# Other SBUF addresses for the activations that TensorE reads: chunk distances of 1,216, 1,152, 1,088 and 1,024 bytes, some of them begun 64 bytes later

## The chip, the cores and the metric

The kernel runs on one core of a Trainium2 chip, as one program and one launch. The metric is the device time of an execution in microseconds (us); lower is better. Before the change it is 2256.78 us, the median of 3 runs (2256.52 to 2257.42).

## The reference: what is computed

One inference step of a decoder trunk with two layers, for 256 prompt tokens and 32 sample tokens (288 together) of width 1024, in float32. Cut to what matters, a layer is:

```python
h = rmsnorm(x, ln1); z = h @ w_in                 # 1024 -> 7168
u, v, bg, cg, xin, ga, gb = split(z)
ya = chunk_gmlp(gelu(u), rmsnorm(gelu(v), ln_v), w_s, b_s) @ w_a
yb = (bg * short_conv(cg * xin)) @ w_b
x = x + (sigmoid(ga) * ya + sigmoid(gb) * yb) @ w_o
x = x + peer(rmsnorm(x, ln2), w_q, k1, k2, u_tab, v_tab)
x = x + sigmoid(rmsnorm(x, ln3) @ w_pg) * (pe @ w_ple)

def peer(xb, ...):                                # 16384 experts of one neuron, 8 heads, top 16
    eid, g = route(xb @ w_q, k1, k2)              # which experts, with which share
    a = gelu(xb . u_tab[eid])
    return sum(g * a * v_tab[eid])
```

## The kernel before

**Precision.** Each float32 matrix product is made of three passes with the type float32r. An operand is split into an upper part (`w_hi`, `h_hi`, `b_hi`; written by ScalarE) and a lower part, what is left of it (`w_lo`, `h_lo`, `b_lo`; a subtraction on VectorE or GpSimd). TensorE adds upper times upper, upper times lower and lower times upper into PSUM. `with_upper` (L1428, L1429) and `with_lower` (L1433) do this for one chunk of 128 features. In these dense products the weights are the stationary operand, in 128 x 128 tiles, and the activations the moving one, with 288 or 256 columns.

**Order of the work.** The weights come as a stream of tiles of 128 x 1024 (512 KB), called units, four to a quad. A unit is loaded by SyncE's queue into `raw`, split, and used by 24 matmuls: 16 with the upper weights, then 8 with the lower ones (`all_chunks`). Each layer goes through:

- the dense products for 288 tokens: the input projection, `w_a`, `w_b`, `w_o`, `w_q`, and later the small embedding and the gate. Their activations are `h_hi`/`h_lo` or `b_hi`/`b_lo`. `b` serves most of the input projection (hence second projection operand), `w_b`, `w_q` and the gate; `h` the rest.
- the expert dots, called the U stage: 128 units for the 256 prompt tokens (`fine_segment` and `mixing_quad`), 256 columns each. The prompt's activations are `prompt_hi` and `prompt_lo`, 8 chunks each. These are views of the bytes of `h_hi` and `h_lo`. In its second part (`mixing_quad`) small float16 matmuls (L1622, L1623) go between the units and turn the routing into a matrix `mat` of shares.
- the expert sums, called the V stage: 128 units (`expert_unit`), 12 matmuls each. Here the rows of the expert table are the moving operand (512 columns) and the activations of `mat` the stationary one. They lie, in upper and lower part, in the first 4 places of `prompt_hi` and `prompt_lo` (`mat_upper` on ScalarE, L679, and `mat_lower` on VectorE, L1217). The very first unit of a layer takes `m_first` instead.

The order is written out by hand, for each engine its own program, with semaphores between them. TensorE waits for the split weights (`hi`, `lo`, and halves of them) and for freed PSUM banks (`evac`).

**Addresses.** Tensors are laid out one behind the other in each partition of SBUF. From the kernel's declarations, in bytes from the partition's start:

| tensor | base | base modulo 512 | modulo 128 | from chunk to chunk |
|---|---|---|---|---|
| `w_hi`, `w_lo` | 32,896 and 41,088 | 128 | 0 | 512 (stationary), 2,048 (moving, V) |
| `h_hi`, `h_lo` | 49,280 and 58,496 | 128 | 0 | 1,152 |
| the same as `prompt_hi`, `prompt_lo` | the same | 128 | 0 | 1,024 |
| `b_hi`, `b_lo` | 163,424 and 172,640 | 96 | 96 | 1,152 |
| `m_first` | 219,744 | 96 | 96 | 512 from one token tile to the next |

A chunk of 288 float32 numbers has 1,152 bytes, one of 256 has 1,024.

Of the kernel before, what the change touches and what calls it, by code (L numbers as in the profile page):

```python
# [4 lines left out]
P = 128  # L5
DEPTH = 2
D = 1024
C = D // P
SEQ, DEC_B, DEC_S = 256, 8, 4
DEC = DEC_B * DEC_S  # L10
T = SEQ + DEC
# [55 lines left out]
F32 = mybir.dt.float32  # L67
F32R = mybir.dt.float32r
# [3 lines left out]
ACT = mybir.ActivationFunctionType  # L72
# [4 lines left out]
def hybrid_trunk(nc, stream, u_rows, x_in, pe_in, conv_in, gains_in, ws_in, ws_blk_in, bias_in, keys_in,  # L77
                 y_out, conv_out, v_out):
    ctx = ExitStack()
    with ctx:  # L80
        def sb(name, shape, dt, where=ctx):
            return where.enter_context(nc.sbuf_tensor(name, shape, dt))

        def sem(name):
            return ctx.enter_context(nc.semaphore(name))
# [5 lines left out]
        h_hi = sb("h_hi", [P, C, T], F32R)  # L91
        h_lo = sb("h_lo", [P, C, T], F32R)
# [17 lines left out]
        front = ExitStack()  # L110
        x = sb("x", [P, C, T], F32, front)
        z = sb("z", [P, 7 * C, T], F32, front)
        t_op = sb("t_op", [P, C, T], F32, front)
        b_hi = sb("b_hi", [P, C, T], F32R, front)
        b_lo = sb("b_lo", [P, C, T], F32R, front)
        ext = sb("ext", [P, C, EXT], F32, front)
        root = sb("root", [P, T], F32, front)
        mixer = ExitStack()
# [19 lines left out]
        mat = sb("mat", [P, KEYS, SEQ], F32)  # L138
        ring2 = sb("ring2", [P, 2, D], F32)
        opening = ExitStack()  # L140
        m_first = sb("m_first", [P, 2, SEQ], F32R, opening)
# [6 lines left out]
        rows = sb("rows", [P, 2, PICKS], U32)  # L148
# [2 lines left out]
        act_s = sb("act_s", [P, PICKS], F32)  # L151
        total = sb("total", [P, BLOCKS], F32)

        prompt_hi = h_hi[:, :, :].rearrange("p c t -> p (c t)")[:, 0:C * SEQ].rearrange("p (c t) -> p c t", c=C)
        prompt_lo = h_lo[:, :, :].rearrange("p c t -> p (c t)")[:, 0:C * SEQ].rearrange("p (c t) -> p c t", c=C)
        copies = ring2[:, 0, :].rearrange("p (c k) -> p c k", c=C)
        hots = [hot_a, hot_b]
        ring = [ring2[:, 0, :], ring2[:, 1, :], ring_c[:, :]]
# [85 lines left out]
        m_hi = sem("m_hi")  # L244
# [27 lines left out]
        def unit_ap(tensor, k):  # L272
            return tensor[:, bass.ds(k, 1), :].rearrange("p o n -> p (o n)")
# [168 lines left out]
        def _(act):  # L442
# [19 lines left out]
            for L in range(DEPTH):  # L462
# [48 lines left out]
                def upper(dst, src, scale=1.0):  # L511
                    act.activation(dst, src, ACT.Copy, scale=scale).then_inc(op_hi, 1)
# [118 lines left out]
                for c in range(C):  # L631
                    step(Q_Q + 1 + c // 4, c % 4)
                    act.wait_ge(t_ok, L * T_OPS + (3 * C + c + 1))
                    upper(prompt_hi[:, c, :], t_op[:, c, 0:SEQ])
                for b in range(PER_BLOCK):
                    a = act.activation(copies[:, :, b * DEC:b * DEC + DEC], t_op[:, :, SEQ:T], ACT.Copy)
                a.then_inc(copies_ok, 1)
# [38 lines left out]
                    act.activation(ps[:, j, 0:SEQ], ps[:, j, 0:SEQ], ACT.Gelu_apprx_tanh).then_inc(au_ok, 1)  # L676

                def mat_upper(e, j):
                    act.activation(prompt_hi[:, j, :], unit_ap(mat, e), ACT.Copy).then_inc(m_hi, 1)  # L679

                def rest_of_ones(u, j):
                    if j == 2:
# [148 lines left out]
        def _(dve):  # L831
# [29 lines left out]
            for L in range(DEPTH):  # L861
# [185 lines left out]
                for c in range(C):  # L1047
                    evacuate(Q_Q + 1 + c // 4, c % 4, z[:, 4 + c, :], root[:, :])
                    normalised(2, c, x)
                    ahead(Q_Q + 1 + c // 4, c % 4)  # L1050
                    dve.wait_ge(op_hi, L * PREPS + (6 * C + c + 1))
                    dve.tensor_tensor(prompt_lo[:, c, :], t_op[:, c, 0:SEQ], prompt_hi[:, c, :].bitcast(F32),
                                      ALU.subtract).then_inc(op_lo, 1)
                for j in range(4):
                    evacuate(Q_Q + 3, j, z[:, 12 + j, :], root[:, :])
# [158 lines left out]

                def mat_lower(e, j):
                    dve.wait_ge(m_hi, L * KEYS + e + 1)
                    dve.tensor_tensor(prompt_lo[:, j, :], unit_ap(mat, e), prompt_hi[:, j, :].bitcast(F32),  # L1217
                                      ALU.subtract).then_inc(m_lo, 1)

                dve.wait_ge(m_hi, L * KEYS + 1)  # L1220
# [186 lines left out]
        def _(pe):  # L1407
# [13 lines left out]
            for L in range(DEPTH):  # L1421
# [3 lines left out]
                def with_upper(out, j, col, rhs_hi, rhs_lo, first):  # L1425

                    wh = w_hi[:, j % 2, col:col + P]
                    pe.matmul(out, wh, rhs_hi, start=first, stop=False)  # L1428
                    pe.matmul(out, wh, rhs_lo, start=False, stop=False)  # L1429

                def with_lower(out, j, col, rhs_hi, last):

                    return pe.matmul(out, w_lo[:, j % 2, col:col + P], rhs_hi, start=False, stop=last)  # L1433
# [129 lines left out]
                for c in range(C):  # L1563
                    m = pe.transpose(ps[:, 4 + c // 4, c % 4 * P:c % 4 * P + P],
                                     copies[:, c, :], ident[:, :])
                m.then_inc(xs_ok, 1)
                pe.wait_ge(evac, e0 + (4 + 4 * (Q_Q + 4)))
                for r in range(BLOCKS):
# [3 lines left out]
                    for half in range(2):  # L1572
                        at = r % 2 * 2 * KEYS + half * KEYS
                        if r < S_BLOCKS:
                            for b in range(PER_BLOCK):
                                m = pe.matmul(ps[b * DEC:b * DEC + DEC, 6 + g % 2, at:at + KEYS],
                                              z[:, 2 * (r * PER_BLOCK + b) + half, SEQ:T], keys[:, half, :],
                                              start=True, stop=True)
# [8 lines left out]
                def fine_segment(first, quads):  # L1587

                    pe.sem_inc(passed, 1)
                    with pe.Fori(first, first + quads) as i:  # L1590
                        for j in range(4):
                            out = ps[:, j, 0:SEQ]
                            pe.wait_ge(evac, e0 + i * 4 + (4 * Q_U + j + 1))
                            pe.wait_ge(hi, u0 + i * 4 + (4 * Q_U + j + 1))
                            for c in range(C):
                                with_upper(out, j, c * P, prompt_hi[:, c, :], prompt_lo[:, c, :], c == 0)
                            pe.wait_ge(lo_half, L * LOWS + i * 4 + (j + 1))
                            for c in range(C // 2):
                                m = with_lower(out, j, c * P, prompt_hi[:, c, :], False)
                            m.then_inc(mm_half, 1)  # L1600
                            pe.wait_ge(lo, u0 + i * 4 + (4 * Q_U + j + 1))
                            for c in range(C // 2, C):
                                m = with_lower(out, j, c * P, prompt_hi[:, c, :], c == C - 1)
                            m.then_inc(mm, 1)

                fine_segment(0, U_TOP + 1)
# [19 lines left out]
                def mixing_quad(i, group_behind):  # L1626

                    for j in range(4):
                        out = ps[:, j, 0:SEQ]
                        pe.wait_ge(evac, e0 + i * 4 + (4 * (Q_U + U_TOP + U_ONLY) + j + 1))  # L1630
                        pe.wait_ge(hi, u0 + i * 4 + (4 * (Q_U + U_TOP + U_ONLY) + j + 1))
                        for c in range(C):
                            with_upper(out, j, c * P, prompt_hi[:, c, :], prompt_lo[:, c, :], c == 0)
                            if group_behind[j] == c + 1:
                                group(i, j)
                        for c in range(C):
                            if c == 0:
                                pe.wait_ge(lo_half, L * LOWS + i * 4 + (N_FINE + j + 1))
                            if c == C // 2:
                                pe.wait_ge(lo, u0 + i * 4 + (4 * (Q_U + U_TOP + U_ONLY) + j + 1))  # L1640
                            m = with_lower(out, j, c * P, prompt_hi[:, c, :], c == C - 1)
                            if c == C - 1:
                                m.then_inc(mm, 1)
                            if group_behind[j] == C + c + 1:
                                group(i, j)
# [5 lines left out]
                def expert_unit(q, j, e, first=False, last=False):  # L1651

                    pe.wait_ge(m_lo, L * KEYS + e + 1)
                    for half in range(2):
                        if half == 0:
                            pe.wait_ge(v_lo, L * KEYS + e + 1)
                        else:
                            pe.wait_ge(lo, u0 + q * 4 + (j + 1))
                        for tile in range(TILES):
                            at = slice(tile * P, tile * P + P)  # L1660
                            m_up = m_first[:, 0, at] if first else prompt_hi[:, j, at]
                            m_low = m_first[:, 1, at] if first else prompt_lo[:, j, at]
                            out = ps[:, 4 + 2 * tile + half, :]
                            wh = w_hi[:, j % 2, half * 512:half * 512 + 512]
                            wl = w_lo[:, j % 2, half * 512:half * 512 + 512]
                            pe.matmul(out, m_up, wh, start=first, stop=False)  # L1666
                            pe.matmul(out, m_up, wl, start=False, stop=False)  # L1667
                            m = pe.matmul(out, m_low, wh, start=False, stop=last)  # L1668
                        if half == 0:
                            m.then_inc(v_half, 1)  # L1670
                    m.then_inc(mm, 1)
# [58 lines left out]
            for c in range(C):  # L1730
                pe.wait_ge(sq_ok, DEPTH * SQUARES + c + 1)
                m = pe.matmul(ps[:, 4, 0:T], ones[:, :], sq[:, c, :], start=(c == 0), stop=(c == C - 1))
# [83 lines left out]
```

## Time and profile before

| | |
|---|---|
| median of 3 runs | 2256.78 us |
| the profiled execution | 2256.85 us |
| its span, first to last instruction | 2255.1 us |
| TensorE matmuls busy | 2234.5 us (99% of the span), 15,792 |
| TensorE weight loads busy | 2101.2 us (93%) |
| VectorE busy | 1702.7 us (76%) |
| ScalarE busy | 1353.2 us (60%) |
| GpSimd busy | 855.3 us (38%) |
| mean DMA rate | 205 GB/s |

PE is TensorE's matmul side, PEld its weight load side, which runs beside it. Matmuls overlap in the pipeline: one of 256 columns is shown some 280 ns long though the next starts 120 ns after it. So the time of a stage follows from the distance between starts, that is, the length of a stretch over the number of matmuls in it, and not from the lengths. Differences between lengths still show where a matmul was held up.

### The profile page before, as it was taken

The numbers are of one execution on the slowest core, as the hardware profiler recorded it, in microseconds if no ns is written. First come the engines' busy times: TensorE is split into PE (matmuls) and PEld (weight loads), VectorE is DVE, ScalarE is ACT, GpSimd is POOL, SyncE is SP. The second block draws the span as 40 slices with busy tenths as digits, with TensorE's granted clock in tenths as the row PEclk, the third lists the DMA queues.
The fourth block names the chain that finished last, engine by engine and source line by source line (L and its number), as shares of the span: only waits on it lengthen the run. The fifth ranks groups of instructions, "written<-read, shape, count | busy, mean of one in ns | idle before, by whom it ended". The sixth has DMA issues, their size and how long they took to land.

```text
span 2255.1 us, 49289 instructions
## 1 busy us (share of the span) xinstructions
PE 2234.5 (99%) x15792; PEld 2101.2 (93%) x15792; DVE 1702.7 (76%) x3283; ACT 1353.2 (60%) x2705; POOL 855.3 (38%) x766
## 2 busy tenths in 40 slices
PE   8999999999999999999999999999999999999998
PEld 8999999999999888888999999999999998888887
DVE  6556769965888788788874567699578888887887
ACT  6544545567777655555764545555677775555555
POOL 3100108888777222121031001188877771211110
PEclk9999999999999999999999999999999999999999
DMA  6444454555444788788554445455554448887873
GB/s 222 161 142 168 169 172 162 183 178 185 151 156 158 251 312 313 278 306 296 173 188 163 141 167 185 140 184 182 181 177 152 155 158 282 305 325 268 306 276 138
DMA packets 127141, 462.94 MB, mean 205 GB/s; under 512 B 14704, under 2 KB 14864, under 8 KB 126288
## 3 DMA queue, kind: packets, MB, share of 16 engines
q1 hardware_dynamic: 106416, 385.20, 47.4%
q0 software_dynamic: 20640, 76.68, 11.6%
q8 instruction: 44, 0.72, 0.1%
q14 instruction: 41, 0.34, 0.0%
HBM read 457.87 MB, written 3.95 MB: 205 GB/s over the span
## 4 chain that ended last, share of the span: by engine, by line
PE 97%; DVE 2%; issue 1%; ACT 0%; POOLq 0%; POOL 0%; DVEq 0%; ACTq 0%
PE ps L1428 21%; PE ps L1433 20%; PE ps L1429 20%; PE ps L1666 10%; PE ps L1668 10%; PE ps L1667 10%; PE ps L1622 1%; PE ps L1623 1%; PE ps L1581 1%; PE ps L1544 0%; DVE w_lo L867 0%; POOLq L316 0%; DVE h_lo L906 0%; PE ps L1546 0%; PE ps L1527 0%
## 5 line engine op out<-in xcount | busy, mean ns | idle before, releaser
L390 POOL TENSOR_TENSOR w_lo<-raw,w_hi 128x512 fp32r<-128x512 f32 x508 | 645.8, 1293 | 268.1 <-ACT w_hi L491 165.9
L1428 PE MATMUL ps<-h_hi,w_hi 128*128 128x256 f32 (+1 forms) x2592 | 661.5, 291 | 9.8 <-DVE h_lo L848 7.8
L1429 PE MATMUL ps<-h_lo,w_hi 128*128 128x256 f32 (+1 forms) x2592 | 649.7, 286 | 0.0
L1428 PEld LDWEIGHTS ps<-h_hi,w_hi 128*128 128x128 f32 x2592 | 494.4, 191 | 11.1 <-issue 8.9
L1429 PEld LDWEIGHTS ps<-h_lo,w_hi 128*128 128x128 f32 x2592 | 494.8, 191 | 0.2
L469 ACT ACTIVATE w_hi<-raw 128x1024 fp32r<-128x1024 f32 x334 | 351.5, 1052 | 190.9 <-PE ps L1433 190.0
L1236 DVE TENSOR_TENSOR w_lo<-raw,w_hi 128x512 fp32r<-128x512 f32 x504 | 347.6, 690 | 120.4 <-ACT w_hi L717 82.6
L867 DVE TENSOR_TENSOR w_lo<-raw,w_hi 128x1024 fp32r<-128x1024 f32 x208 | 256.5, 1233 | 186.6 <-ACT w_hi L469 185.6
L1666 PE MATMUL ps<-w_hi,h_hi 128*128 128x512 f32 x1016 | 395.2, 389 | 0.0
L1668 PE MATMUL ps<-w_hi,h_lo 128*128 128x512 f32 x1016 | 395.2, 389 | 0.0
L1667 PE MATMUL ps<-w_lo,h_hi 128*128 128x512 f32 x1016 | 395.2, 389 | 0.0
L1433 PE MATMUL ps<-h_hi,w_lo 128*128 128x256 f32 (+1 forms) x2592 | 375.2, 286 | 0.0
L1433 PEld LDWEIGHTS ps<-h_hi,w_lo 128*128 128x128 f32 x2592 | 342.0, 191 | 0.1
L1428 PE MATMUL ps<-b_hi,w_hi 128*128 128x288 f32 x1152 | 313.2, 299 | 0.0
L1429 PE MATMUL ps<-b_lo,w_hi 128*128 128x288 f32 x1152 | 310.1, 295 | 0.0
L717 ACT ACTIVATE w_hi<-raw 128x512 fp32r<-128x512 f32 x248 | 156.9, 633 | 192.6 <-PE ps L1668 185.8
L1667 PEld LDWEIGHTS ps<-w_lo,h_hi 128*128 128x128 f32 x1016 | 190.7, 188 | 39.8
L1666 PEld LDWEIGHTS ps<-w_hi,h_hi 128*128 128x128 f32 x1016 | 190.7, 188 | 39.7
L1668 PEld LDWEIGHTS ps<-w_hi,h_lo 128*128 128x128 f32 x1016 | 190.7, 188 | 39.3
L1429 PEld LDWEIGHTS ps<-b_lo,w_hi 128*128 128x128 f32 x1152 | 217.6, 189 | 0.3
L1428 PEld LDWEIGHTS ps<-b_hi,w_hi 128*128 128x128 f32 x1152 | 216.6, 188 | 1.0
L720 ACT ACTIVATE w_hi<-raw 128x512 fp32r<-128x512 f32 x248 | 157.0, 633 | 91.3 <-PE ps L1668 91.2
(225 smaller groups left out, 2972.0 us busy)
## 6 DMA issues: line engine op xcount, KB each, us to landing
raw<-stream SPq DMA_DIRECT2D x730, 512.0 KB, 3.3
bias<-bias_in POOLq DMA_DIRECT2D x2, 1152.0 KB, 6.8
x_keep<-x POOLq DMA_DIRECT2D x2, 1152.0 KB, 5.4
x<-x_keep POOLq DMA_DIRECT2D x2, 1152.0 KB, 10.0
x<-x_in SPq DMA_DIRECT2D x4, 288.0 KB, 5.3
y_out<-t_op SPq DMA_DIRECT2D x4, 288.0 KB, 2.1
ws<-ws_in POOLq DMA_DIRECT2D x2, 512.0 KB, 4.1
ring<-u_rows,rows POOLq DMA_INDIRECT x44, 6.0
```

What stands on the lines that cost most here:

```text
L390: return pool.tensor_tensor(w_lo[:, k % 2, lo_col:hi_col], raw[:, k, lo_col:hi_col], w_hi[:, k % 2, lo_col:hi_col].bitcast(F32), ALU.subtract)
L469: act.activation(w_hi[:, j % 2, :], raw[:, j, :], ACT.Copy).then_inc(hi, 1)
L717: act.activation(w_hi[:, k % 2, 0:D // 2], raw[:, k, 0:D // 2], ACT.Copy).then_inc(v_hi, 1)
L720: act.activation(w_hi[:, k % 2, D // 2:D], raw[:, k, D // 2:D], ACT.Copy).then_inc(hi, 1)
L867: dve.tensor_tensor(w_lo[:, j % 2, :], raw[:, j, :], w_hi[:, j % 2, :].bitcast(F32), ALU.subtract).then_inc(lo, 1)
L1236: dve.tensor_tensor(w_lo[:, k % 2, at:at + D // 2], raw[:, k, at:at + D // 2], w_hi[:, k % 2, at:at + D // 2].bitcast(F32), ALU.subtract). ...
L1428: pe.matmul(out, wh, rhs_hi, start=first, stop=False)
L1429: pe.matmul(out, wh, rhs_lo, start=False, stop=False)
L1433: return pe.matmul(out, w_lo[:, j % 2, col:col + P], rhs_hi, start=False, stop=last)
L1666: pe.matmul(out, m_up, wh, start=first, stop=False)
L1667: pe.matmul(out, m_up, wl, start=False, stop=False)
L1668: m = pe.matmul(out, m_low, wh, start=False, stop=last)
```

## The change

Only addresses change. `b_hi` and `b_lo` are declared with 304 numbers to a chunk, of which 288 are used: the distance goes from 1,152 to 1,216 bytes. What lies behind `b_hi` moves up by 512 bytes (`b_lo`, to 173,152, 96 modulo 512) or by 1,024 (`ext`, `root`, `v_tok`, `ws`, `bias` and smaller ones). `h_hi` and `h_lo` themselves stay, and so does their use in the 288-column products.

The views for the prompt become lists, one for each layer, made by a new function `spaced` (start and distance in numbers of 4 bytes):

| operand | layer 0: start, distance in bytes | layer 1: start, distance |
|---|---|---|
| `prompt_hi`, `prompt_lo` (moving, U stage) | 64; 1,152 | 0; 1,088 |
| `mixed_hi` (stationary, V stage) | 64; 1,024 | 0; 1,024 |
| `mixed_lo` (stationary, V stage) | 64; 1,024 | 64; 1,024 |

No engine has an instruction more or less, none stands in another place, and no wait differs; only line numbers shift.

```diff
@@ -111,8 +111,8 @@
         x = sb("x", [P, C, T], F32, front)
         z = sb("z", [P, 7 * C, T], F32, front)
         t_op = sb("t_op", [P, C, T], F32, front)
-        b_hi = sb("b_hi", [P, C, T], F32R, front)
-        b_lo = sb("b_lo", [P, C, T], F32R, front)
+        b_hi = sb("b_hi", [P, C, 304], F32R, front)[:, :, 0:T]
+        b_lo = sb("b_lo", [P, C, 304], F32R, front)[:, :, 0:T]
         ext = sb("ext", [P, C, EXT], F32, front)
         root = sb("root", [P, T], F32, front)
         mixer = ExitStack()
@@ -151,8 +151,15 @@
         act_s = sb("act_s", [P, PICKS], F32)
         total = sb("total", [P, BLOCKS], F32)
 
-        prompt_hi = h_hi[:, :, :].rearrange("p c t -> p (c t)")[:, 0:C * SEQ].rearrange("p (c t) -> p c t", c=C)
-        prompt_lo = h_lo[:, :, :].rearrange("p c t -> p (c t)")[:, 0:C * SEQ].rearrange("p (c t) -> p c t", c=C)
+        def spaced(tensor, at, stride, n):
+
+            rows = tensor[:, :, :].rearrange("p c t -> p (c t)")
+            return [rows[:, at + k * stride:at + k * stride + SEQ] for k in range(n)]
+
+        prompt_hi = [spaced(h_hi, 16, 288, C), spaced(h_hi, 0, 272, C)]
+        prompt_lo = [spaced(h_lo, 16, 288, C), spaced(h_lo, 0, 272, C)]
+        mixed_hi = [spaced(h_hi, 16, 256, 4), spaced(h_hi, 0, 256, 4)]
+        mixed_lo = [spaced(h_lo, 16, 256, 4), spaced(h_lo, 16, 256, 4)]
         copies = ring2[:, 0, :].rearrange("p (c k) -> p c k", c=C)
         hots = [hot_a, hot_b]
         ring = [ring2[:, 0, :], ring2[:, 1, :], ring_c[:, :]]
@@ -631,7 +638,7 @@
                 for c in range(C):
                     step(Q_Q + 1 + c // 4, c % 4)
                     act.wait_ge(t_ok, L * T_OPS + (3 * C + c + 1))
-                    upper(prompt_hi[:, c, :], t_op[:, c, 0:SEQ])
+                    upper(prompt_hi[L][c], t_op[:, c, 0:SEQ])
                 for b in range(PER_BLOCK):
                     a = act.activation(copies[:, :, b * DEC:b * DEC + DEC], t_op[:, :, SEQ:T], ACT.Copy)
                 a.then_inc(copies_ok, 1)
@@ -676,7 +683,7 @@
                     act.activation(ps[:, j, 0:SEQ], ps[:, j, 0:SEQ], ACT.Gelu_apprx_tanh).then_inc(au_ok, 1)
 
                 def mat_upper(e, j):
-                    act.activation(prompt_hi[:, j, :], unit_ap(mat, e), ACT.Copy).then_inc(m_hi, 1)
+                    act.activation(mixed_hi[L][j], unit_ap(mat, e), ACT.Copy).then_inc(m_hi, 1)
 
                 def rest_of_ones(u, j):
                     if j == 2:
@@ -1049,7 +1056,7 @@
                     normalised(2, c, x)
                     ahead(Q_Q + 1 + c // 4, c % 4)
                     dve.wait_ge(op_hi, L * PREPS + (6 * C + c + 1))
-                    dve.tensor_tensor(prompt_lo[:, c, :], t_op[:, c, 0:SEQ], prompt_hi[:, c, :].bitcast(F32),
+                    dve.tensor_tensor(prompt_lo[L][c], t_op[:, c, 0:SEQ], prompt_hi[L][c].bitcast(F32),
                                       ALU.subtract).then_inc(op_lo, 1)
                 for j in range(4):
                     evacuate(Q_Q + 3, j, z[:, 12 + j, :], root[:, :])
@@ -1214,7 +1221,7 @@
 
                 def mat_lower(e, j):
                     dve.wait_ge(m_hi, L * KEYS + e + 1)
-                    dve.tensor_tensor(prompt_lo[:, j, :], unit_ap(mat, e), prompt_hi[:, j, :].bitcast(F32),
+                    dve.tensor_tensor(mixed_lo[L][j], unit_ap(mat, e), mixed_hi[L][j].bitcast(F32),
                                       ALU.subtract).then_inc(m_lo, 1)
 
                 dve.wait_ge(m_hi, L * KEYS + 1)
@@ -1593,14 +1600,14 @@
                             pe.wait_ge(evac, e0 + i * 4 + (4 * Q_U + j + 1))
                             pe.wait_ge(hi, u0 + i * 4 + (4 * Q_U + j + 1))
                             for c in range(C):
-                                with_upper(out, j, c * P, prompt_hi[:, c, :], prompt_lo[:, c, :], c == 0)
+                                with_upper(out, j, c * P, prompt_hi[L][c], prompt_lo[L][c], c == 0)
                             pe.wait_ge(lo_half, L * LOWS + i * 4 + (j + 1))
                             for c in range(C // 2):
-                                m = with_lower(out, j, c * P, prompt_hi[:, c, :], False)
+                                m = with_lower(out, j, c * P, prompt_hi[L][c], False)
                             m.then_inc(mm_half, 1)
                             pe.wait_ge(lo, u0 + i * 4 + (4 * Q_U + j + 1))
                             for c in range(C // 2, C):
-                                m = with_lower(out, j, c * P, prompt_hi[:, c, :], c == C - 1)
+                                m = with_lower(out, j, c * P, prompt_hi[L][c], c == C - 1)
                             m.then_inc(mm, 1)
 
                 fine_segment(0, U_TOP + 1)
@@ -1630,7 +1637,7 @@
                         pe.wait_ge(evac, e0 + i * 4 + (4 * (Q_U + U_TOP + U_ONLY) + j + 1))
                         pe.wait_ge(hi, u0 + i * 4 + (4 * (Q_U + U_TOP + U_ONLY) + j + 1))
                         for c in range(C):
-                            with_upper(out, j, c * P, prompt_hi[:, c, :], prompt_lo[:, c, :], c == 0)
+                            with_upper(out, j, c * P, prompt_hi[L][c], prompt_lo[L][c], c == 0)
                             if group_behind[j] == c + 1:
                                 group(i, j)
                         for c in range(C):
@@ -1638,7 +1645,7 @@
                                 pe.wait_ge(lo_half, L * LOWS + i * 4 + (N_FINE + j + 1))
                             if c == C // 2:
                                 pe.wait_ge(lo, u0 + i * 4 + (4 * (Q_U + U_TOP + U_ONLY) + j + 1))
-                            m = with_lower(out, j, c * P, prompt_hi[:, c, :], c == C - 1)
+                            m = with_lower(out, j, c * P, prompt_hi[L][c], c == C - 1)
                             if c == C - 1:
                                 m.then_inc(mm, 1)
                             if group_behind[j] == C + c + 1:
@@ -1658,8 +1665,8 @@
                             pe.wait_ge(lo, u0 + q * 4 + (j + 1))
                         for tile in range(TILES):
                             at = slice(tile * P, tile * P + P)
-                            m_up = m_first[:, 0, at] if first else prompt_hi[:, j, at]
-                            m_low = m_first[:, 1, at] if first else prompt_lo[:, j, at]
+                            m_up = m_first[:, 0, at] if first else mixed_hi[L][j][:, at]
+                            m_low = m_first[:, 1, at] if first else mixed_lo[L][j][:, at]
                             out = ps[:, 4 + 2 * tile + half, :]
                             wh = w_hi[:, j % 2, half * 512:half * 512 + 512]
                             wl = w_lo[:, j % 2, half * 512:half * 512 + 512]
```

## Rows read from the trace of the kernel before

**Rows 1.** The page: busy time by engine, then shares of the chain that ended last
```profile
PE 2234.5 (99%) x15792; PEld 2101.2 (93%) x15792; DVE 1702.7 (76%) x3283; ACT 1353.2 (60%) x2705; POOL 855.3 (38%) x766
PEclk9999999999999999999999999999999999999999
PE 97%; DVE 2%; issue 1%; ACT 0%; POOLq 0%; POOL 0%; DVEq 0%; ACTq 0%
```

**Rows 2.** Busy time by stretch: U, U with routing, V; layer 0
```profile
core 0: us, PE busy (x) PEld busy (x) DVE busy (x) ACT busy (x) POOL busy (x), PEclk, DMA share, GB/s
337.50:499.06 161.56, 161.56 (x1347) 161.41 (x1347) 134.15 (x533) 98.50 (x222) 138.76 (x109) 1.00 0.50 172
499.63:740.08 240.45, 240.13 (x2247) 237.06 (x2244) 186.51 (x265) 175.19 (x415) 185.62 (x147) 1.00 0.47 164
742.98:1088.45 345.47, 345.47 (x1526) 286.02 (x1525) 282.54 (x479) 199.85 (x383) 60.62 (x64) 1.00 0.84 291
```

**Rows 3.** TensorE's groups by line and shape: count, busy us, mean ns, idle before
```profile
L1428 PE MATMUL ps<-h_hi,w_hi 128*128 128x256 f32 x2048 | 511.5, 288 | 0.0
L1668 PE MATMUL ps<-w_hi,h_lo 128*128 128x512 f32 x1016 | 395.2, 389 | 0.0
L1428 PE MATMUL ps<-b_hi,w_hi 128*128 128x288 f32 x1152 | 313.2, 299 | 0.0
L1429 PE MATMUL ps<-b_lo,w_hi 128*128 128x288 f32 x1152 | 310.1, 295 | 0.0
L1433 PE MATMUL ps<-b_hi,w_lo 128*128 128x288 f32 x1152 | 179.3, 295 | 0.0
L1428 PE MATMUL ps<-h_hi,w_hi 128*128 128x288 f32 x544 | 149.9, 302 | 9.8 <-DVE h_lo L848 7.8 <-DVE h_lo L906 2.0
L1429 PE MATMUL ps<-h_lo,w_hi 128*128 128x288 f32 x544 | 148.7, 297 | 0.0
L1433 PE MATMUL ps<-h_hi,w_lo 128*128 128x288 f32 x544 | 87.1, 297 | 0.0
```

**Rows 4.** PE busy time by stretch: dense work on b, on h
```profile
149.22:200.22 51.00, 51.00 (x385) 1.00 0.46 162
200.22:225.78 25.56, 25.56 (x194) 1.00 0.48 165
```

**Rows 5.** V stage: matmuls on m_first in time order, then lengths min/median/max
```profile
740.84 0.39 PE L1667 MATMUL ps<-w_lo,m_first 128*128 128x512 f32 x1
741.07 0.40 PE L1668 MATMUL ps<-w_hi,m_first 128*128 128x512 f32 x1
...
743.17 0.40 PE L1668 MATMUL ps<-w_hi,m_first 128*128 128x512 f32 x1
L1667 PE MATMUL ps<-w_lo,m_first x4: 392/394/397, 740.8 to 742.9; 128*128 128x512 f32 x4
L1667 PE MATMUL ps<-w_lo,h_hi x294: 389/389/389, 800.1 to 999.3; 128*128 128x512 f32 x147
```

**Rows 6.** U stage: its last matmul alone, then that line's lengths min/median/max
```profile
L1433 PE MATMUL ps<-h_hi,w_lo 128*128 128x256 f32 x1 | 0.3, 279 | 0.0
L1433 PE MATMUL ps<-h_hi,w_lo x445: 279/283/283, 339.9 to 499.0; 128*128 128x256 f32 x149
```

**Rows 7.** Lengths of L1433's matmuls with 288 columns, on h, on b; L1217's
```profile
L1433 PE MATMUL ps<-h_hi,w_lo x59: 292/295/302, 202.7 to 225.4; 128*128 128x288 f32 x59
L1433 PE MATMUL ps<-b_hi,w_lo x124: 290/295/300, 151.9 to 200.0; 128*128 128x288 f32 x124
L1217 DVE TENSOR_TENSOR h_lo<-mat,h_hi x254: 414/418/426, 740.6 to 2198.1; 128x256 fp32r<-128x256 f32 x127
```

## The prediction

> **What bounds the kernel now.** I read the page first. In the part with the busy times TensorE is busy for 99% of the span, and the chain that ended last lies 97% on it [rows 1]. The granted clock is 9 tenths or more in all 40 slices and 1.00 in each stage that I ask for below, which is the level of 2.4 GHz, so no clock is left to win. The kernel ends when its 15,792 matmuls have gone through one after another, and the question of this change is only the distance from one matmul's start to the next (called the step here).
>
> The table by stages of the first layer comes next [rows 2]. In the first 161.56 us of the expert dots (the 256-column matmuls of the U stage) there are 56 units of 24, 1344 matmuls: a step of 161.56 / 1344 = 120.2 ns. The expert sums (the V stage) take 345.47 us for 127 units of 12, 1524 matmuls: 226.7 ns. (The counts in the rows are two or three higher, since matmuls that began before the stretch still run in it.) Nobody waits in these stages: no idle time stands before any matmul group there [rows 3]. The other engines have room: in V the busiest is VectorE with 282.54 of 345.47 us (82%), in U GpSimd with 138.76 of 161.56 us (86%).
>
> Now the surplus. At 2.4 GHz 256 columns last 106.7 ns, 288 last 120.0 and 512 last 213.3. So a step costs 13.5 ns over its columns in U and 13.4 in V. The dense stages with 288 columns give 51.00 us / 384 = 132.8 ns for b_hi and b_lo (surplus 12.8) and 25.56 / 192 = 133.1 ns for h_hi and h_lo (surplus 13.1) [rows 4]. The surplus is about 13 ns for every length, paid 14,300 times, some 190 us in all. It is the only thing that an address can change.
>
> Does it depend on addresses? Three rows say that a part of it does.
> - The matmuls that stream b are shorter than those that stream h, at the same width: 299 against 302 ns at L1428, 295 against 297 at L1429 and L1433 [rows 3]. The chunks of b begin 96 bytes past a multiple of 128, those of h on a multiple of 128. In whole steps the difference is only 0.3 ns (132.8 against 133.1).
> - One expert unit per layer takes its stationary operand from m_first, which begins 96 bytes past a multiple of 128, where h_hi begins on one. Its matmuls last 392 to 397 ns (median 394) where the others of that line last 389 [rows 5]. Its starts go from 740.84 to 743.17 us over ten steps, 233 ns each, against 226.7: +6.3 ns.
> - The last 256-column matmul of the U stage, which has no weight load going on beside it, lasts 279 ns; with one the median is 283 [rows 6]. So about 4 ns of the surplus come from the weight load's reads meeting the moving operand's reads.
>
> **The change, part by part.** No instruction is added, removed or moved on any queue, and no wait changes; only addresses do. On the moved operands ScalarE and VectorE write the same number of elements in one contiguous run. L1217's write takes 418 ns [rows 7] and VectorE has 18% of V free, so I cost these writes at nothing; were they 20% longer, 84 ns in a unit of 2,720 ns would still be hidden.
>
> Part 1, U stage, 6,144 matmuls (2,048 at L1428 [rows 3] and as many at L1429 and L1433). Before, each chunk begins at the same place modulo 512 (distance 1,024, base 128), and so do the weight chunks. After, layer 0 has a base 64 bytes further and distance 1,152, layer 1 the old base and distance 1,088, so the chunks walk through the positions modulo 512. The nearest row that walks is the 288-column work: h by 128 bytes (surplus 13.1), b by 128 from a shifted base (12.8 by steps, and 2 to 3 ns shorter in the matmuls themselves). Bounds: below, the meeting with the weight load goes altogether, -4 ns, 6,144 x 4 = -24.6 us. Above, each matmul becomes the worst that h shows: L1433 on h has 292 / 295 / 302 ns as least, median and most [rows 7], so +7 ns, +43 us. I take the nearest row for a changed moving address, b against h, between its 0.3 and its 2: -1.2 ns. Term: -7.4 us.
>
> Part 2, V stage. Here the moved operands are the stationary ones; the moving weights stay. In layer 0 all 1,524 weight loads (m_first aside) begin 64 bytes later; in layer 1 only those of h_lo, one in three, 508. So 2,032 loads. Bounds: below -4 ns each, -8.1 us; above the +6.3 ns of m_first, +12.8 us. All these bases stay multiples of 64 bytes, as h_hi's is, while m_first's is 32 past one; the row they are nearest to by that is the unchanged 226.7 ns. Term: 0.
>
> Part 3, b at 1,216 apart, 3,456 matmuls. The bases stay 32 bytes past a multiple of 64; only the order in which the chunks visit positions changes. L1433 on b has 290 / 295 / 300 ns [rows 7], so the bounds are -5 and +5 ns, -17 and +17 us, if each matmul became the best or the worst seen. The mean over many positions should be what the mean over the old ones is. Term: 0. The 288-column work on h keeps its addresses: 0.
>
> At one place the skill speaks against any effect at all. In the rows the step for 512 columns is 226.7 ns. The Trainium skill (TensorE: Matmul & The Clock Gate, "Wait — 56ns, not 53.3ns?") puts the distance of warm matmuls at the columns over 2.4 GHz plus about 2.5 ns, 215.8 ns for 512, and the same page ("Step-by-step: what each phase is for") says that moving operand and weights have independent read ports, so that loading steals nothing. This trace is 11 ns above the first and, with 279 against 283 ns, does not bear out the second. The skill's Advanced Engine Details and Errata ("SBUF Cachelines") counts in lines of 16 bytes; by that m_first would be placed as well as h_hi, and the 233 against 227 ns speaks against it.
>
> Sum, against the profiled execution's own 2256.85 us (span 2255.1 and 1.75 around it; the median of the runs is 2256.78, so nothing is lost between the two): 2256.85 - 7.4 + 0 + 0 = 2249.4 us.
>
> **The rivals.**
> Rival 1, nothing changes. What decides would be the place within 64 bytes, which U and V keep (multiples of 64 before and after) and b keeps too (32 past). For it: U and V, with one position, and h, with four positions modulo 512, all have the same surplus within 0.4 ns (13.5, 13.4, 13.1), which looks like one fixed price. Against it: 283 against 279 ns. Time 2256.8 us. The rule of independent ports in the Trainium skill's page on TensorE, cited above, would end here too.
>
> Rival 2, slower: the weight loads of the V stage. If what m_first pays is not for being 32 past a multiple of 64 but for not beginning on a multiple of 128, the layer 0 stationary operands (base 64 past one) pay it too, and h_lo in layer 1. Price 6.3 ns x 2,032 = +12.8 us: 2269.6 us, with layer 0's V stage 9.6 us longer and layer 1's 3.2. It decides as soon as the cost per load is over 3.6 ns (then it outweighs the 7.4 us of U). For it: it is the only row with a shifted stationary operand, and it shows +6.3 ns in both matmul length and step. If a shifted moving operand paid the like, U would add up to its +43 us. Against it: b's shifted moving operand pays nothing.
>
> Rival 3, a large gain: the walk through positions ends the meeting of the two reads in U, and the 64 bytes do in V: -24.6 - 8.1 = -32.7 us, 2224.2 us. For it: in U and V moving and stationary operand both begin at 128 modulo 512 in every single matmul, and the change ends that. Against it: h walks and has nearly the same surplus.
>
> **Chances and range.** Forecast (a small gain, 2240 to 2254): 0.34, of which 0.31 below the line of 0.2% (4.5 us, about what can be told from no change) and 0.03 within it. Rival 1: 0.24, of which 0.20 within, 0.02 on each side. Rival 2 and its extension to U: 0.33, of which 0.32 slower by over 0.2% and 0.01 within. Rival 3: 0.09. Faster 0.31 + 0.02 + 0.09 = 0.42; same 0.03 + 0.20 + 0.01 = 0.24; slower 0.02 + 0.32 = 0.34. The range for 8 in 10 goes from 2229 (leaving out most of rival 3) to 2284 (rival 2 with a little of its extension to U, +14 us); the likeliest case alone has 2240 to 2254.
>
> **What the profile after would show.** Forecast right: the U stage of each layer 3 to 4 us shorter, 256-column matmuls at about 282 instead of 283 ns and below, V still 226.7 ns a step. Rival 1: 120.2, 226.7 and 132.8 ns again, only the order of long and short matmuls inside a unit changed. Rival 2: V's step at about 233 ns in layer 0 and about 229 in layer 1, with h_lo's loads alone the dear ones there. Rival 3: steps near 116 ns. I would be wrong in kind if the two layers moved in opposite directions in U, if b moved by more than 5 us, or if an idle time before PE appeared.

## The result

The changed kernel takes 2262.98 us, the median of 11 runs (2262.55 to 2263.69), against 2256.94 us before in as many runs: a ratio of 1.0027, 95% interval 1.0019 to 1.0035. It is 6.0 us slower. The forecast was 7.4 us faster; 2263 lies within the range, but the sign was wrong.

The profile after says where it went, for nothing else moved. These are TensorE's busy times in stretches cut at the first matmul of a stage: U's first 56 units, U with routing, V; layer 0, then layer 1. The columns are those of [rows 4]. Layer 0 before is in [rows 2] (161.56, 240.45 and 345.47 us; those stretches begin 0.4 us ahead of the stages, which doesn't change the lengths). Layer 1 before:

```profile
1455.23:1616.73 161.50, 161.50 (x1348) 1.00 0.50 173
1617.30:1857.76 240.46, 239.72 (x2244) 1.00 0.48 163
1860.66:2206.10 345.44, 345.44 (x1526) 1.00 0.83 291
```

Both layers after:

```profile
337.57:495.93 158.36, 158.26 (x1348) 1.00 0.53 176
496.50:733.98 237.48, 236.73 (x2243) 1.00 0.50 165
736.88:1092.48 355.60, 355.60 (x1525) 1.00 0.84 283
1458.73:1618.09 159.36, 159.36 (x1347) 1.00 0.53 175
1618.66:1856.95 238.29, 237.53 (x2244) 1.00 0.50 165
1859.85:2212.05 352.20, 352.20 (x1525) 1.00 0.84 286
```

U became shorter in both layers: by 3.20 + 2.97 = 6.2 us in layer 0 and 2.14 + 2.17 = 4.3 in layer 1, 10.5 in all. V became longer: 355.60 - 345.47 = 10.1 us and 352.20 - 345.44 = 6.8, 16.9 in all. The dense work on b hardly moved, from 51.00 us [rows 4] to 50.91 for the same 384 matmuls of layer 0:

```profile
149.41:200.32 50.91, 50.91 (x385) 1.00 0.50 160
```

Scaled up to all 3,456 that is -0.8 us. The sum, -10.5 + 16.9 - 0.8 = +5.6 us, meets the span's 2261.1 - 2255.1 = +6.0 to 0.4 us. TensorE is still what bounds the kernel, and no wait took anybody's place: in U and V its groups still have no idle time before them. The groups that answer to [rows 3] (L1428 is now L1435, L1429 is L1436, L1433 is L1440, L1666 to L1668 are L1673 to L1675):

```profile
L1435 PE MATMUL ps<-h_hi,w_hi 128*128 128x256 f32 x2048 | 505.2, 285 | 0.1
L1675 PE MATMUL ps<-w_hi,h_lo 128*128 128x512 f32 x1016 | 402.7, 396 | 0.0
L1674 PE MATMUL ps<-w_lo,h_hi 128*128 128x512 f32 x1016 | 400.0, 394 | 0.0
L1673 PE MATMUL ps<-w_hi,h_hi 128*128 128x512 f32 x1016 | 398.5, 392 | 0.0
L1436 PE MATMUL ps<-b_lo,w_hi 128*128 128x288 f32 x1152 | 310.4, 294 | 0.0
```

The 256-column group fell from 288 to 285 ns, the 512-column ones rose from 389 to 392, 394 and 396. V's step is 355.60 / 1524 = 233.3 ns in layer 0 (226.7 before) and 231.1 in layer 1.

### The profile page after: what moved, and what is told of

Read it like the earlier page. It is cut to its first block, busy times and chain, and to the rows that moved or that the text cites. A ratio compares the mean times of both kernels' runs of the same rounds, so it can differ in the third digit from the quotient of the medians.

```text
span 2261.1 us, 49289 instructions
## 1 busy us (share of the span) xinstructions
PE 2240.2 (99%) x15792; PEld 2090.6 (92%) x15792; DVE 1708.6 (76%) x3283; ACT 1353.2 (60%) x2705; POOL 855.0 (38%) x766
## 4 chain that ended last, share of the span: by engine, by line
PE 97%; DVE 2%; issue 1%; ACT 0%; POOLq 0%; POOL 0%; DVEq 0%; ACTq 0%
PE ps L1435 21%; PE ps L1440 20%; PE ps L1436 20%; PE ps L1675 11%; PE ps L1674 11%; PE ps L1673 10%; PE ps L1629 1%; PE ps L1630 1%; PE ps L1588 1%; PE ps L1551 0%; POOLq L323 0%; DVE w_lo L874 0%; DVE h_lo L913 0%; PE ps L1553 0%; PE ps L1534 0%
## 5 line engine op out<-in xcount | busy, mean ns | idle before, releaser
L1435 PE MATMUL ps<-h_hi,w_hi 128*128 128x256 f32 (+1 forms) x2592 | 655.4, 289 | 9.6 <-DVE h_lo L855 7.5
L1436 PE MATMUL ps<-h_lo,w_hi 128*128 128x256 f32 (+1 forms) x2592 | 643.4, 284 | 0.0
L1435 PEld LDWEIGHTS ps<-h_hi,w_hi 128*128 128x128 f32 x2592 | 488.8, 189 | 11.1 <-issue 8.9
L1436 PEld LDWEIGHTS ps<-h_lo,w_hi 128*128 128x128 f32 x2592 | 488.9, 189 | 0.2
L1675 PE MATMUL ps<-w_hi,h_lo 128*128 128x512 f32 x1016 | 402.7, 396 | 0.0
L1674 PE MATMUL ps<-w_lo,h_hi 128*128 128x512 f32 x1016 | 400.0, 394 | 0.0
L1673 PE MATMUL ps<-w_hi,h_hi 128*128 128x512 f32 x1016 | 398.5, 392 | 0.0
L1440 PE MATMUL ps<-h_hi,w_lo 128*128 128x256 f32 (+1 forms) x2592 | 371.2, 284 | 0.0
L1440 PEld LDWEIGHTS ps<-h_hi,w_lo 128*128 128x128 f32 x2592 | 337.6, 189 | 0.1
L1435 PE MATMUL ps<-b_hi,w_hi 128*128 128x288 f32 x1152 | 313.9, 299 | 0.0
L1436 PE MATMUL ps<-b_lo,w_hi 128*128 128x288 f32 x1152 | 310.4, 294 | 0.0
L1674 PEld LDWEIGHTS ps<-w_lo,h_hi 128*128 128x128 f32 x1016 | 190.8, 188 | 47.3
L1673 PEld LDWEIGHTS ps<-w_hi,h_hi 128*128 128x128 f32 x1016 | 191.0, 188 | 44.1
L1675 PEld LDWEIGHTS ps<-w_hi,h_lo 128*128 128x128 f32 x1016 | 190.9, 188 | 43.8
L1435 PEld LDWEIGHTS ps<-b_hi,w_hi 128*128 128x128 f32 x1152 | 216.7, 188 | 1.0
L1436 PEld LDWEIGHTS ps<-b_lo,w_hi 128*128 128x128 f32 x1152 | 217.1, 188 | 0.3
```

## The experiments

All keep the kernel's arithmetic; only addresses differ. Stage times are read as above. Where an expectation gives one number for U (402.6 us before), it is both parts and the 0.57 us between them. In the diffs `spaced(tensor, start, distance, n)` counts numbers of 4 bytes.

**The two halves of the change apart.**

```diff
 # u_moved_only: the change's prompt_hi, prompt_lo; b as before
+        mixed_hi = [spaced(h_hi, 0, 256, 4), spaced(h_hi, 0, 256, 4)]   # and mixed_lo
 # v_moved_only: the change's mixed_hi, mixed_lo; b as before
+        prompt_hi = [spaced(h_hi, 0, 256, C), spaced(h_hi, 0, 256, C)]  # and prompt_lo
```

> Only the prompt's activations of the expert dots lie where the change puts them (64 bytes later and 1,152 apart in layer 0, 1,088 apart in layer 1); the stationary operands of the expert sums and b are as before. Theory (the gain of the dots and the loss of the sums are separate effects that add): U 396.4 us in layer 0 and 398.2 in layer 1 against 402.6 before, V 345.5 us in both, in all 10.5 us less than before, about 2246.4 us. Rival (the V stage is slow because of what the U stage leaves behind, a rhythm and not its own addresses): V stays at 355.6 and 352.2 us, in all no gain.

> Only the stationary operands of the expert sums are moved as in the change (both parts 64 bytes later in layer 0, the lower part alone in layer 1). Theory (the address of the weight load sets V's step): V 355.6 us in layer 0 and 352.2 in layer 1, U 402.6 us in both as before, in all +16.9 us, about 2273.8 us. Rival (rhythm carried over from the U stage): V 345.5 us, in all 2256.9 us.

u_moved_only: 2246.81 us against 2257.22, ratio 0.9952 (0.9938 to 0.9965), -10.4 us. v_moved_only: 2274.21 us, 1.0076 (1.0062 to 1.0090), +17.0 us. In u_moved_only U's four parts are 158.36, 237.47, 159.36 and 238.29 us, as in the change, and V's two:

```profile
737.57:1083.01 345.44, 345.44 (x1525) 1.00 0.86 291
1850.51:2195.95 345.44, 345.44 (x1525) 1.00 0.86 291
```

v_moved_only has V of 355.60 and 352.21 us and U of before. The effects are separate, each belongs to its own stage's addresses, and they add: -10.4 + 17.0, with b's -0.8, is +5.8 against the measured +6.0. Nothing of U's change is carried into V.

**V: which starts are dear?**

```diff
+        mixed_hi = [spaced(h_hi, 32, 256, 4), spaced(h_hi, 8, 256, 4)]    # v_128_and_32, and mixed_lo
+        mixed_hi = [spaced(h_hi, 64, 256, 4), spaced(h_hi, 128, 256, 4)]  # v_256_and_512, and mixed_lo
```

> Two probes of the V stage, all else as before: in layer 0 both stationary operands begin 128 bytes later (again on a multiple of 128), in layer 1 32 bytes later. Theory 1 (a weight load must begin on a multiple of 128 bytes): layer 0 345.5 us (226.7 ns a step), layer 1 355.6 (233.3). Theory 2 (each weight load must begin at the same place modulo 512 as the moving operand, 128): both about 355.6 us. Theory 3 (only halves of 64 bytes matter otherwise, and the 64 were a case of their own): layer 1 differs from 355.6 us in either direction.

> Over what distance does V's favourable place return? All as before but the stationary operands of the expert sums: 256 bytes later in layer 0, 512 bytes later in layer 1. The run at 128 bytes gave 354.2 us. Theory period 512: layer 0 slow (352 to 356 us), layer 1 345.5. Theory period 256: both 345.5. Theory that only the very start of before is good: both slow.

V with the stationary operands 128 and 32 bytes later (one run, 2276.30 us):

```profile
743.77:1097.92 354.15, 354.15 (x1525) 1.00 0.85 284
1869.81:2225.41 355.60, 355.60 (x1526) 1.00 0.84 283
```

and 256 and 512 bytes later (one run, 2257.43 us):

```profile
743.95:1089.39 345.44, 345.44 (x1525) 1.00 0.85 291
1861.25:2206.69 345.44, 345.44 (x1525) 1.00 0.86 291
```

The 128 bytes refute theory 1 of the first of these, which was my rival 2's rule too: a start on a multiple of 128 is not enough. 256 bytes bring the old time back, and so do 512: in V what counts repeats every 256 bytes.

**Absolute or relative?** All that lies from the split weights on was moved by 64 bytes, and layer 1's operands in h back to their old place modulo 512.

```diff
+        sb("pad_w", [P, 16], F32)
         w_hi = sb("w_hi", [P, 2, D], F32R)
 ...
+        prompt_hi = [spaced(h_hi, 0, 256, C), spaced(h_hi, 112, 256, C)]  # and prompt_lo
+        mixed_hi = [spaced(h_hi, 0, 256, 4), spaced(h_hi, 112, 256, 4)]   # and mixed_lo
```

> Is it the absolute start of a stationary operand that counts in V, or its place relative to the moving one? The split weights begin 64 bytes later than before (192 modulo 512), and all that lies behind them with them. In V they are the moving operand. Layer 0: the stationary operands of V begin at 192 modulo 512 too; layer 1: at 128 modulo 512, the old value. Theory relative: V 345.5 us in layer 0 and 352 to 356 in layer 1; U, where the roles are turned round, 402.6 us in layer 0 (moving and stationary both at 192) and less, near 397, in layer 1 (moving at 128, stationary at 192). Theory absolute: V 352 to 356 us in layer 0 and 345.5 in layer 1.

One run, 2249.22 us. U (first 56 units) and V of layer 0, then of layer 1:

```profile
338.93:500.48 161.55, 161.55 (x1347) 1.00 0.53 173
...
744.41:1089.88 345.47, 345.47 (x1525) 1.00 0.86 291
1456.30:1609.42 153.12, 152.90 (x1347) 1.00 0.55 182
...
1849.63:2198.46 348.83, 348.83 (x1525) 1.00 0.85 289
```

Relative it is. Layer 0, where both operands moved together, is as before to 0.01 us; layer 1, where the operand in h has its old address and only the weights moved, is not. Its 348.83 us miss the 352 I gave as the least. And its U holds a surprise: with the moving operand 64 bytes before the stationary one, 153.12 us, a step of 113.9 ns, 6.3 below before and below anything I had thought open but for rival 3. (Counted modulo 512 the moving operand lies 448 bytes after the stationary one here; in the later versions with U 192 bytes later it lies 192 after it and gives 153.1 us too. That is what speaks for a period of 256 bytes in U.)

**U: distance or start?**

```diff
+        prompt_hi = [spaced(h_hi, 16, 256, C), spaced(h_hi, 0, 288, C)]   # u_one_by_one, and prompt_lo
+        prompt_hi = [spaced(h_hi, 0, 280, C), spaced(h_hi, 0, 264, C)]    # u_1120_and_1056, and prompt_lo
```

> Two probes of the U stage, all else as before: layer 0 has the 64 bytes alone (distance 1,024 as before), layer 1 the distance 1,152 alone (start as before). Theory A (the walk through positions ends the meeting of the two reads, the 64 bytes do nothing): layer 0 402.6 us, layer 1 about 396.4. Theory B (the 64 bytes do it): layer 0 about 396.4 us, layer 1 402.6. If layer 0 is longer than 402.6 us, the 64 bytes cost in U too and the walk pays more than it seems.

> Two more distances for the moving chunks of U, all else as before: 1,120 bytes in layer 0 and 1,056 in layer 1, so that they walk in steps of 96 and of 32 bytes modulo 512 and begin off the multiples of 64 at every second chunk. Theory (any walk ends the coincidence with the stationary chunks, and no single place is much better than another): 395 to 399 us in both layers. Rival (off the multiples of 64 the reads cost more, as the 233 ns with a stationary operand there might say): over 399 us in both.

u_one_by_one, one run, 2244.28 us; the two first parts of U, 64 bytes later alone and distance 1,152 alone:

```profile
337.84:496.55 158.71, 158.62 (x1347) 1.00 0.53 176
...
1449.59:1607.54 157.95, 157.93 (x1347) 1.00 0.53 177
```

Neither theory alone: each of the two does it. The 64 bytes give 397.0 us for the whole of U, the distance 395.6, both together in the change 396.4. So U pays the 120 ns a step only where every matmul has moving and stationary operand beginning alike modulo 256. With the distance 1,152 every second chunk still begins so, and yet this is the shortest U of the three: the price does not add up chunk by chunk, and a moving operand 128 bytes later throughout was not run. u_1120_and_1056 (2251.04 us) has 159.07 and 159.74 us, 399.0 and 399.9 for the whole: at the upper end of the expected 395 to 399 us and just over it, so between theory and rival. In these two a walk that leaves the multiples of 64 is a little dearer than one that keeps to them, but still cheaper than the coincidence.

**Places between, for both stages.**

```diff
+        prompt_hi = [spaced(h_hi, 40, 256, C), spaced(h_hi, 56, 256, C)]  # places_96_and_32
+        mixed_hi = [spaced(h_hi, 40, 256, 4), spaced(h_hi, 56, 256, 4)]   # and the lower parts
```

> The places between, b as before. The activations of U and of V begin 160 bytes later in layer 0 and 224 bytes later in layer 1. In U the moving operand is then 96 and 32 bytes before the stationary one (modulo 256), in V the stationary one is 96 and 32 before the moving one. Known: U 402.6 us at 0, 397.0 at 64 behind, 390.4 at 64 before; V 345.5 at 0, 348.8 with the stationary one 64 before, 354.2 at 128, 355.6 at 32 and at 64 behind. If the time runs smoothly with the place: U near 393 us in both layers, V near 351 in layer 0 and 347 in layer 1. Rival (places off the multiples of 64 are dear whatever the side): V 355.6 us in layer 1, U over 397 us in both.

One run, 2268.23 us. V is 355.60 us in both layers, U's first part 158.25 and 159.35. The time does not run smoothly with the place. For V the rival is borne out; U stays at 397.8 and 398.4 us as a whole, as the rival has it, though only just over its 397. With the runs above:

| stationary later than moving in V by (modulo 256) | V, us | | moving later than stationary in U by | U, first 56 units, us |
|---|---|---|---|---|
| 0 (also 256 and 512) | 345.4 | | 0 | 161.5 |
| 32 | 355.6 | | 64 | 158.7 |
| 64 | 355.6 | | 160 | 158.3 |
| 128 | 354.2 | | 192 | 153.1 or 158.7 (below) |
| 160 | 355.6 | | 224 | 159.4 |
| 192 | 348.8 | | walk by 128 | 158.0 |
| 224 | 355.6 | | walk by 64, by 96, by 32 | 159.4, 159.1, 159.7 |

The two halves count in opposite directions: a stationary operand 64 later is a moving one 192 later. So the place that is best in U (moving 192 later) is among the dearest in V. Most places stand for one program in one run.

**Better versions.**

```diff
+        prompt_hi = [spaced(h_hi, 0, 288, C), spaced(h_hi, 0, 288, C)]    # u_1152_b_1216
+        prompt_hi = [spaced(h_hi, 48, 256, C), spaced(h_hi, 48, 256, C)]  # the others; prompt_lo alike
 # all: mixed_hi, mixed_lo as before; b at the distance in the name (1,280: begun 64 before the weights' place)
```

> The version to which the runs so far point: the prompt's activations 1,152 bytes apart from the old start in both layers, b 1,216 apart, the stationary operands of the expert sums where they were. If the effects add: U 395.6 us in both layers (-7.0 each), V 345.5 in both, b -0.3 us a layer, in all about 2242.2 us. Rival (b's new distance does nothing, its 0.7 us were noise): 2242.9 us and the dense work on b as long as before, 230.76 us a layer.

> Built on the last runs' finding that only the place of the moving operand relative to the stationary one counts, modulo 256, and that 64 bytes before it is the best one seen (113.7 ns a step in U). U: both parts begin 192 bytes later, 1,024 apart, in both layers, which is 64 before the weights' place. V as before. b: start and distance (1,280 bytes) put every chunk at the same 64 before. If the theory holds: U 390.4 us in each layer (-12.1 each), V 345.5, b's 1,728 matmuls a layer 5 to 6 ns shorter each, 220 to 222 us against 230.75: in all 2212 to 2216 us. If the gain at that place belongs to 256 columns alone, b stays near 230 us a layer and the whole is about 2232 us. Rival (not the relative place but the absolute one of the shifted weights made the 113.7 ns): U 397 us or more.

> The best of each part: U's activations 192 bytes later and 1,024 apart in both layers, V's stationary operands at the old place, b 1,216 apart as in the change. If stage times add: U 390.3 us a layer (-12.3), V 345.4, b 230.4 a layer (-0.35): 2256.9 - 24.6 - 0.7, about 2231.7 us, 3.5 us below the run with b 1,280 apart. If that run's remaining difference was something else than b, the time stays at 2234 to 2235 us.

u_1152_b_1216: 2242.61 us, ratio 0.9936 (0.9922 to 0.9950), as expected. u_192_b_1280: 2235.24 us, 0.9904 (0.9887 to 0.9920): U gave what was expected, 153.07 us for its first part, but b did not, so the time misses both figures given. With every chunk 64 bytes before, its 384 matmuls take 51.31 us, 0.3 more than before: the good place of U is no good place with 288 columns. u_192_b_1216 should then have been 3.5 us better and was 8.6 worse: 2243.87 us, 0.9941 (0.9928 to 0.9955). Its U, at the very addresses of u_192_b_1280, ran at another pace. L1440's matmuls in it, then the same matmuls (there L1441) with b 1,280 apart (min/median/max ns):

```profile
L1440 PE MATMUL ps<-h_hi,w_lo x400: 281/281/281, 345.0 to 484.4; 128*128 128x256 f32 x134
```
```profile
L1441 PE MATMUL ps<-h_hi,w_lo x408: 276/276/276, 346.6 to 483.4; 128*128 128x256 f32 x136
```

**Two rhythms at the same addresses.** The two versions had run on different chips. Both once more on one chip, with a third program beside them:

> The program with b 1,280 apart once more, now on the same chip as the next two. Theory (the way into the stage decides, the same for a program on every chip): the first 56 units of U at 113.5 ns a step again, U 390.3 us a layer, 2235.2 us. Rival (the chip decides): the same rhythm as the next two runs, whatever it is.

> The program with b 1,216 apart once more on this chip. Theory (way into the stage): 117.7 ns a step again, U 396.7 and 395.8 us, 2243.9 us. Rival (chip): the same rhythm as the run with 1,280, so if that is the fast one, U 390.3 us a layer and about 2231.7 us.

> A third program with the same addresses in U (192 bytes later, 1,024 apart), b as before. Theory (way into the stage): either rhythm, 2232.5 us with the fast one in both layers or about 2244.5 us with the slow one, perhaps one layer of each. Rival (chip): the same rhythm as the two runs beside it.

again_1280: 2235.74 us (2 runs); again_1216: 2243.80 us (3 runs); u_192_b_1152: 2232.54 us (2 runs), ratio 0.9892 (0.9863 to 0.9921), the best version found. U's first part in them, layer 0 and layer 1; again_1280:

```profile
339.08:492.32 153.24, 152.89 (x1348) 1.00 0.55 182
...
1446.25:1599.20 152.95, 152.73 (x1348) 1.00 0.55 182
```

again_1216:

```profile
337.80:496.51 158.71, 158.62 (x1348) 1.00 0.53 176
...
1449.10:1607.56 158.46, 158.46 (x1348) 1.00 0.53 176
```

u_192_b_1152:

```profile
338.09:491.35 153.26, 152.87 (x1348) 1.00 0.55 182
...
1443.33:1596.26 152.93, 152.71 (x1348) 1.00 0.55 182
```

The chip is not what decides: on one chip each program keeps its rhythm. So the addresses in U allow two steady rhythms, 113.3 ns a step and 117.8. What picks one must lie in the program's way into the stage or in its timing: in the traces no instruction of these 56 units reads or writes a tensor whose address b's distance moves. How one is picked was not found. The traces show only the entry itself: with b 1,280 apart the first unit begins at 118 ns a step, has one step of 122 or 123 ns, and goes on at 113 to 114; with b 1,152 apart its first step is longer (206 or 207 ns against 201) and the fast pace is there at once; with 1,216 the first step is 201 ns and the 118 ns stay. No run aimed at forcing either. The slow rhythm is also the one of u_one_by_one's layer 0, with U 64 bytes later: 158.71 us there too. So the table's value at 64, and any other that one program alone gave, may be one of several that the place allows; no run tells.

## Why the prediction was wrong, point by point

- **What bounds the kernel**: right. Only the step changed, nothing waits, and the writes at other addresses cost nothing.
- **U, -7.4 us**: right in sign and in that the moving operand's place decides, too small. Measured -10.5, that is 10.5 / 6,144 = 1.7 ns a matmul where I took 1.2. The nearest row (b against h) understated it, perhaps since h already walks by 128 bytes and meets the weights' place modulo 256 at only every second chunk, while U before met it at each; no run tested this. My lower bound was wrong as well: the 4 ns, read from one matmul of 279 ns against 283, are no floor. With the weight loads beside them the matmuls of u_192_b_1280 last 276 ns, and the step fell by 6.3 ns.
- **V, 0: this is the step that failed.** I sorted the positions by what was left modulo 64 and put the shifted operands with the unchanged 226.7 ns, because they too lay on multiples of 64. The runs show that this class means nothing for V. What counts is the distance from the moving operand modulo 256: 64 bytes later cost as much (355.6 us) as 32 later. The term put at 0 measured +16.9 us. The row that knew was the one I set aside, m_first's 233 ns [rows 5]: its operand lies 96 bytes past a multiple of 128 and thus 224 behind the weights' place modulo 256, and 224 gives 233.3 ns a step over the whole stage.
- **b, 0**: -0.8 us, right within the reading.
- **Rival 1** (nothing changes) is refuted; the equal surplus of 13 ns, which spoke for it, was no fixed price. 113.3 ns leaves a surplus of 6.6. The rule of independent read ports in the Trainium skill (TensorE: Matmul & The Clock Gate, "Step-by-step: what each phase is for") does not describe these steps: one operand moved against the other changes them by up to 6.7 ns.
- **Rival 2** had the right stage, sign and nearly the price in layer 0 (+9.6 forecast, +10.1 measured) by a wrong rule. Not beginning on a multiple of 128 is not the cause, since 128 bytes later is dear as well. In layer 1 it gave the 508 moved loads 6.3 ns each, +3.2 us; they cost 6.8 us, 13.3 ns each. A third of the loads moved brought two thirds of the loss. The starts in layer 1 show it (second column, the length):

```profile
1999.90 0.39 PE L1673 MATMUL ps<-w_hi,h_hi 128*128 128x512 f32 x1
2000.12 0.39 PE L1674 MATMUL ps<-w_lo,h_hi 128*128 128x512 f32 x1
2000.35 0.40 PE L1675 MATMUL ps<-w_hi,h_lo 128*128 128x512 f32 x1
2000.59 0.39 PE L1673 MATMUL ps<-w_hi,h_hi 128*128 128x512 f32 x1
```

  From L1673 to the next L1673 it is 0.69 us instead of 0.68. Rows of 0.01 us are too coarse for the rest, so here are the distances in ns, averaged over the whole stage: 228.3 behind L1673, 229.1 behind L1674 and 235.8 behind L1675, against 226.9, 226.8 and 226.4 before. Most of the growth comes behind L1675, the one matmul whose stationary operand was moved, but its neighbours lengthen too.
- **Rival 3** (a large gain in U) did not happen in this change, but its mark, steps below what I took for the floor of 116 ns, did in the later runs.

Why a start modulo 256 matters is not shown. That the reads of the two operands meet in one part of the memory is a guess, and the lengths of the weight loads bear it out only in part. In U they last 192 ns where both operands begin alike and 188 or 189 elsewhere, in the slow rhythm as in the fast; in V they last 188 in either case, before (L1668's) and after (L1675's), though V's step changed by 6.7 ns. U's rows, first the kernel before, then u_192_b_1280 (fast) and u_192_b_1216 (slow):

```profile
L1433 PEld LDWEIGHTS ps<-h_hi,w_lo x392: 192/192/192, 345.6 to 484.6; 128*128 128x128 f32 x196
```
```profile
L1441 PEld LDWEIGHTS ps<-h_hi,w_lo x408: 187/188/188, 346.5 to 483.3; 128*128 128x128 f32 x136
```
```profile
L1440 PEld LDWEIGHTS ps<-h_hi,w_lo x400: 187/188/192, 344.9 to 484.3; 128*128 128x128 f32 x134
```

## What to carry to other kernels

When float32r matmuls run back to back, the place of the moving operand relative to the stationary one, modulo 256 bytes, was worth 5% of a step of 256 columns here (120.2 against 113.9 ns) and 3% of one of 512 (233.3 against 226.7), and the best place was another in each stage: test each by itself. A single odd unit in a trace (here m_first's) is an experiment that somebody already made; ask what it shares with the change before sorting it away. And add stage by stage: a change of 6 us here was -10 and +17, and half of it undone is a gain.

## What the runs showed of the hardware that I had not expected

- The steady steps are multiples of 6.67 ns. The 512-column and the 256-column step before differ by 106.7 ns, 0.417 ns a column, so 6.67 ns are 16 columns, 64 bytes of each row. 113.3 ns is 17 of them, 120.0 is 18 (the steady part of U before) and 226.7 is 34. Elsewhere a group or a mean is: three steps of V in layer 1 after the change make 693.3 ns, 104 of them, three of U's slow rhythm 353.3, 53 of them, and layer 0's 233.3 (35) is the mean of steps of 230 to 236 ns.
- Two steady rhythms, 113.3 and 117.8 ns, exist at the same addresses. Each lasted through some 50 units without a break. Each of the three programs kept its own in all its runs, two of them on two chips. So equal addresses do not guarantee equal steps: a change far ahead of a stage (b's distance) was worth 12 us in it (780.6 against 792.5 us for both layers), 11 of them in the first 56 units.
- The same place that gives 256 columns their best step leaves 288 columns with 133.6 ns (51.31 / 384), above the 132.8 of before.
